# Freeing waits at the phase changes of a two-layer trunk, and moving takes and norms on VectorE

**Profiler page.** The page is one execution under the profiler, slowest core; times in us unless marked ns, Lnnn a source line. Parts: engine busy times, 40 slices in busy tenths (PEclk is TensorE's granted clock), DMA queues, the critical chain, the costliest instruction groups (busy, mean ns, idle before and its releaser), DMA issues.

```text
span 2483.9 us, 41230 instructions
## 1 busy us (share of the span) xinstructions
PE 2382.1 (96%) x16768; PEld 2307.9 (93%) x16768; DVE 1628.5 (66%) x2086; ACT 648.6 (26%) x1359; POOL 1071.9 (43%) x636
## 2 busy tenths in 40 slices
PE   6888989999999999999999999999999999999997
PEld 6777889989999999999988999998999999999995
DVE  7767943367766666666775553576766776666686
ACT  5334421154222122222223101114222221212223
POOL 5500034258444443444447533447644444444330
PEclk9899999999999999999999999999999999999998
DMA  7887941111111111111101111110111111111112
GB/s 299 292 298 260 313 151 44 35 35 60 43 46 49 44 42 43 51 51 52 43 31 44 62 50 43 51 35 28 59 52 43 51 43 48 46 45 41 43 35 76
DMA packets 79125, 197.27 MB, mean 79 GB/s; under 512 B 27376, under 2 KB 35056, under 8 KB 78832
## 3 DMA queue, kind: packets, MB, share of 16 engines
q1 hardware_dynamic: 62544, 154.13, 18.4%
q10 hardware_dynamic: 16416, 40.70, 4.7%
HBM read 175.57 MB, written 19.23 MB: 78 GB/s over the span
## 4 chain that ended last, share of the span: by engine, by line
PE 84%; DVE 7%; DVEq 3%; DMA 2%; ACT 2%; issue 2%; POOL 1%; POOLq 0%; SPq 0%; ACTq 0%
PE bank L719 16%; PE bank L721 16%; PE bank L720 16%; PE bank L1037 8%; PE bank L1039 8%; PE bank L1038 8%; PE bank L1026 1%; DMA ADA<-in_wada 1%; DVEq L2336 1%; PE bank L1028 1%; PE bank L1027 1%; PE bank L701 1%; PE bank L1201 1%; PE bank L1202 1%; PE bank L856 1%
## 5 line engine op out<-in xcount | busy, mean ns | idle before, releaser
L719 PE MATMUL bank<-HH,WH 128*128 128x344 f32 x2712 | 868.6, 320 | 0.0
L720 PE MATMUL bank<-HL,WH 128*128 128x344 f32 x2712 | 867.2, 320 | 0.0
L721 PE MATMUL bank<-HH,WL 128*128 128x344 f32 x2712 | 867.1, 320 | 0.0
L493 POOL TENSOR_TENSOR WH<-RAW,ZERO 128x1024 fp32r<-128x1024 f32 x178 | 365.8, 2055 | 1156.0 <-PE bank L721 524.9
L495 POOL TENSOR_TENSOR WL<-RAW,WH 128x1024 fp32r<-128x1024 f32 x178 | 507.0, 2848 | 14.0
L721 PEld LDWEIGHTS bank<-HH,WL 128*128 128x128 f32 x2712 | 510.5, 188 | 0.0
L719 PEld LDWEIGHTS bank<-HH,WH 128*128 128x128 f32 x2712 | 510.2, 188 | 0.0
L720 PEld LDWEIGHTS bank<-HL,WH 128*128 128x128 f32 x2712 | 510.1, 188 | 0.0
L2148 DVE SCALAR_TENSOR_TENSOR X<-bank,MOD,X 128x344 f32<-128x344 f32 (+1 forms) x480 | 273.8, 571 | 327.0 <-PE bank L1039 242.6
L1037 PE MATMUL bank<-GH,WH 128*128 128x344 f32 x1248 | 410.0, 329 | 12.6 <-DVE X L2172 7.5
L1039 PE MATMUL bank<-GH,WL 128*128 128x344 f32 x1248 | 401.7, 322 | 0.0
(11 more groups left out here) (357 smaller groups left out, 2736.8 us busy)
## 6 DMA issues: line engine op xcount, KB each, us to landing
RAW<-in_wstream SPq DMA_DIRECT2D x188, 512.0 KB, 3.3
ADA<-in_wada ACTq DMA_DIRECT2D x38, 1024.0 KB, 6.4
s_pack<-PKA SPq DMA_DIRECT2D x7, 832.0 KB, 7.0
PKA<-s_pack SPq DMA_DIRECT2D x10, 512.0 KB, 6.2
XRAW<-in_xT SPq DMA_DIRECT2D x8, 516.0 KB, 15.3
X<-in_xT SPq DMA_DIRECT2D x1, 4128.0 KB, 13.8
ADA<-in_wada SPq DMA_DIRECT2D x4, 1024.0 KB, 8.0
UALL<-in_wada SPq DMA_DIRECT2D x4, 1024.0 KB, 18.1
```

The costliest lines, as they stand in the source:

```text
L493: pool.tensor_tensor(WH[:, slot, :], RAW[:, slot % 2, :], bc(ZERO[:, :], [128, 1024]), ALU.add).then_inc(s_hi, 1)
L719: pe.matmul(o, wh, hh, start=k == 0, stop=False)
L720: pe.matmul(o, wh, hl, start=False, stop=False)
L721: m = pe.matmul(o, wl, hh, start=False, stop=k == KC - 1)
```

**Old kernel.**

- time, median of 3 runs: 2483.34 us (2482.96 to 2484.53)
- profiled execution, own time: 2485.72 us
- span of the profiled execution: 2483.9 us
- granted TensorE clock, mean: 0.986
- PE busy: 2382.1 us (96%)
- PEld busy: 2307.9 us (93%)
- DVE busy: 1628.5 us (66%)
- ACT busy: 648.6 us (26%)
- POOL busy: 1071.9 us (43%)
- PE's share of the chain that ended last: 84% (DVE 7%)

**Computes.**

```python
def short_conv_mixer(h, buf, w_in, conv_w, w_out):
    z = h @ w_in
    gate_b, gate_c, v = z[..., :D_CONV], z[..., D_CONV:2 * D_CONV], z[..., 2 * D_CONV:]
    conv_out, new_buf = causal_dwconv(gate_c * v, buf, conv_w)
    return (gate_b * conv_out) @ w_out, new_buf

def conv_ffn(h, buf, w_up, conv_w, conv_b, w_down):
    up = h @ w_up
    conv_out, new_buf = causal_dwconv(up, buf, conv_w)
    conv_out = conv_out + conv_b
    val, gate = conv_out[..., :D_FF], conv_out[..., D_FF:]
    return (jax.nn.gelu(gate) * val) @ w_down, new_buf

    # for each of the two layers
    x = layer_norm(ALPHA * x + gate[:, None, :] * m, p['ln_g'][i, 0], p['ln_b'][i, 0])
    h = modulate(x, shift, scale)
    f, fb = conv_ffn(h, ffn_buf[i], p['ffn_w_up'][i], p['ffn_conv_w'][i], p['ffn_conv_b'][i], p['ffn_w_down'][i])
    x = layer_norm(ALPHA * x + gate[:, None, :] * f, p['ln_g'][i, 1], p['ln_b'][i, 1])
```

**Change tried.**

- TensorE's unit of the second third waits for the first Newton operation of the last third, which has read the variance bank (new semaphore), instead of for the first half scaled.
- ScalarE's waits for the last low half of h (`s_h`) ahead of the evictions go. In the short convolution that wait, with the two stores of FFN state that follow it, moves into the call between its first and second chunk, right ahead of the wait for these stores.
- VectorE's wait for ScalarE's evictions (`s_ev`) ahead of the takes in an FFN goes; the takes keep their wait for the down item.
- In an FFN's last chunk two takes stand before the second convolution (`ahead`), one within it and two behind.
- In the norms at the tails, takes stand between the Newton operations, and the others move accordingly.

```diff
@@ -316,6 +316,7 @@
         s_sq = sem("half_squares_ready")
         s_var = sem("variance_done")
         s_sd = sem("inverse_deviation_ready")
+        s_nv = sem("variance_bank_read")
         s_xn = sem("half_normalized")
         s_smp = sem("sample_h_ready")
         s_hhi = sem("half_h_hi_ready")
@@ -1233,7 +1234,7 @@
                 pe.wait_ge(*h_ready(li, 1))
                 lows(0, 1)
                 lows(1, 1)
-                pe.wait_ge(s_xn, 2 * (3 * li + 2) + 1)
+                pe.wait_ge(s_nv, 3 * li + 3)
                 unit(2, 1)
                 pe.wait_ge(s_xn, 2 * (3 * li + 2) + 2)
                 unit(3, 1)
@@ -1715,15 +1716,13 @@
 
             layer_norm(0)
             act.wait_ge(s_late, 32)
-            act.wait_ge(s_h, 3)
             ffn(0, UP_F0, C_F0, 0)
             layer_norm(1)
 
-            act.wait_ge(s_h, H_DVE[1] + 2)
-            act.dma_start(fb[0], FB[:, :, :]).then_inc(s_fout, 16)
-            act.dma_start(fs1[0], STF[:, :, 1, :]).then_inc(s_fout, 16)
-
             def next_constants():
+                act.wait_ge(s_h, H_DVE[1] + 2)
+                act.dma_start(fb[0], FB[:, :, :]).then_inc(s_fout, 16)
+                act.dma_start(fs1[0], STF[:, :, 1, :]).then_inc(s_fout, 16)
                 act.wait_ge(s_fout, 32)
                 act.dma_start(CWF[:, :, :, :], cwf[1]).then_inc(s_late, 16)
                 act.dma_start(STF[:, :, :, :], stf[1]).then_inc(s_late, 16)
@@ -1731,7 +1730,6 @@
             short_conv(UP_SC, C_SC, next_constants)
             layer_norm(2)
             act.wait_ge(s_late, 64)
-            act.wait_ge(s_h, H_DVE[2] + 2)
             ffn(2, UP_F1, C_F1, FC)
             layer_norm(3)
 
@@ -2183,15 +2181,18 @@
                         x = X[:, 4 * h:4 * h + 4, cols[t]]
                         tt(x, x, bc(BK[MB[li][t]][:, 0:TH].unsqueeze(1), [128, 4, TH]), S_).then_inc(s_cent, 1)
 
-                def newton(t):
+                def newton(t, between=lambda: None):
 
                     r, y = LT[:, t % 2, :], BK[MB[li][t]][:, 0:TH]
                     dve.wait_ge(s_sd, 3 * li + t + 1)
-                    stt(y, BK[VB[li][t]][:, 0:TH], EPS, r, A, M)
+                    stt(y, BK[VB[li][t]][:, 0:TH], EPS, r, A, M).then_inc(s_nv, 1)
+                    between()
                     fence()
                     stt(y, y, -0.5, r, M, M)
+                    between()
                     fence()
                     stt(y, y, 1.5, r, A, M)
+                    between()
                     fence()
 
                 def scale(t, h):
@@ -2242,15 +2243,16 @@
                     take(24, 1, 4, 5)
                     center(0, (1,))
                     take(24, 1, 5, 8)
-                    take(32, 2, 0, 3)
-                    newton(0)
-                    take(32, 2, 3, 4)
+                    take(32, 2, 0, 2)
+                    rest = iter(range(2, 8))
+                    one = lambda: [take(32, 2, o, o + 1) for o in (next(rest),)]
+                    newton(0, one)
                     scale(0, 0)
-                    take(32, 2, 4, 5)
+                    one()
+                    one()
                     scale(0, 1)
-                    take(32, 2, 5, 7)
+                    one()
                     center(1, (0,))
-                    take(32, 2, 7, 8)
                     take(40, 2, 0, 1)
                     center(1, (1,))
                     take(40, 2, 1, 8)
@@ -2275,13 +2277,14 @@
                     center(0, (1,))
                     take(24, 2, 5, 8)
                     take(32, 1, 0, 4)
-                    newton(0)
-                    take(32, 1, 4, 5)
+                    rest = iter(range(4, 8))
+                    one = lambda: [take(32, 1, o, o + 1) for o in (next(rest),)]
+                    newton(0, one)
                     scale(0, 0)
-                    take(32, 1, 5, 6)
+                    one()
+                    take(40, 2, 0, 2)
                     scale(0, 1)
-                    take(32, 1, 6, 8)
-                    take(40, 2, 0, 6)
+                    take(40, 2, 2, 6)
                     center(1, (0,))
                     take(40, 2, 6, 7)
                     center(1, (1,))
@@ -2322,7 +2325,7 @@
                 dve.wait_ge(s_ghi, c_all)
                 tt(GL[:, slot, :], rows[0], GH[:, slot, :].bitcast(F32), S_).then_inc(s_g2, 1)
 
-            def ffn_conv(cc, u0, between=None, rows=CROWS[0], taken=(3, 6)):
+            def ffn_conv(cc, u0, between=None, rows=CROWS[0], taken=(3, 6), ahead=None):
 
                 cwr = CWF[:, :, :, :].rearrange("p a b c -> p (a b) c")
                 for i, vg in enumerate((1, 0)):
@@ -2330,6 +2333,8 @@
                     row = 2 * cc + vg
                     cw = [cwr[:, bass.ds(row, 1), i:i + 1].rearrange("p a b -> p (a b)") for i in range(2)]
                     st = [STF[:, bass.ds(row, 1), i, :].rearrange("p a b -> p (a b)") for i in range(2)]
+                    if vg == 0 and ahead:
+                        ahead()
                     dve.wait_ge(s_ev, 3 * u0 + taken[i] + 6 * cc)
                     stt(Tr[:, 0:SEQ], Ur[:, 1:1 + SEQ], cw[1], Tr[:, 0:SEQ], M, A)
                     stt(Tr[:, SEQ:NT], st[1], cw[1], Tr[:, SEQ:NT], M, A)
@@ -2364,9 +2369,6 @@
                 def two_groups(a, count):
                     for h in range(count):
                         ffn_work(4 * a + 2 + 2 * h, u0, c0, gel0, (2 + 2 * h) % 4)
-                        if h == 0:
-
-                            dve.wait_ge(s_ev, 3 * (u0 + 8) + 24 * a)
                         take_down(d0 + 48 * a + 24 * h, gsec)
                         ffn_work(4 * a + 3 + 2 * h, u0, c0, gel0, (3 + 2 * h) % 4)
 
@@ -2375,10 +2377,10 @@
                 two_groups(4, 1)
 
                 ffn_work(FC - 2, u0, c0, gel0, (FC - 2) % 4)
-                ffn_conv(FC - 1, u0, lambda: tail_take(li, 0, gsec, 0, 0, 2))
-                tail_take(li, 0, gsec, 0, 2, 4)
+                ffn_conv(FC - 1, u0, lambda: tail_take(li, 0, gsec, 0, 2, 3), ahead=lambda: tail_take(li, 0, gsec, 0, 0, 2))
+                tail_take(li, 0, gsec, 0, 3, 5)
                 ffn_product(FC - 1, gel0)
-                tail_take(li, 0, gsec, 0, 4, 8)
+                tail_take(li, 0, gsec, 0, 5, 8)
                 hidden_split(c0 + FC, (FC - 1) % 4)
                 ln_constants(li, li == 3)
                 tail_take(li, 8, gsec, 1, 0, 8)
```

**Forecast.** After the first 325 us TensorE was taken to set the end. Gains of 8.8 + 7.6 + 4 us less 6.8 us for the stores gave 13.6 us, so 2469.7 us; predicted 2470 us, 8 in 10 between 2462 and 2478.

**Outcome.** Change in run time: -0.94%.

The changed kernel takes 2462.14 us (median of 4 runs, 2461.58 to 2462.77) against 2483.94 us before (median of 4 runs; the 2483.34 us stated ahead is the median of the first three of them). The ratio is 0.9906 (95% interval 0.9894 to 0.9917): 0.94% faster, about 23 us by the ratio and 21.8 us by the medians. The spans of the two profiled executions differ by 24.1 us.

A forecast was written before the change was run, and what follows sets the result against it.

The forecast's parts named there:

- at the norms: After each norm: TensorE's 4.8 us wait for the normalized half vanishes, its 5.8 us wait before the last third shrinks; 7.6 us gained.
- its own last half of h still has to be ready, which I put at 3 us kept: Before the norms' last third: ScalarE evicts sooner but still needs its own half of h, so 3 of 5.8 us stay.
- First takes: Start of each FFN: without VectorE's wait for evictions, 2 x 2.6 us stalls and 1.8 us half clock each go, 8.8 us.
- Tails: FFN tails: of 7.5 us waits for takes, 4 us gained by takes ahead of the convolution and inside the Newton steps.
- The fear that the stalls would return two items later: FFN tails: two takes ahead delay the convolution by 1.2 us, so much of each 2.2 us stall should return later.
- The slower case: Whole kernel: new short stalls draw half clock, leaving 4 us gain against 6.9 + 1.8 us store loss; 2488 us, chance 0.03.
- Stores: Short convolution: ScalarE waits for the stores to land, about 2 us slack; 5 us lost plus 1.8 us by the clock.

**Why the forecast had the direction and not the size.**

The forecast was 2470 us, 8 in 10 between 2462 and 2478 us, by a sum of -13.6 us. Measured are 2462.14 us, at the very edge of that range; the ratio of 0.9906 makes 2460.0 us of the 2483.34 us from which the forecast started, below it. The change was worth 22 to 23 us.

What each part was worth is read from the traces: the start of the same matmul in two kernels is subtracted, and where the difference jumps, TensorE won or lost time. These steps are those of one execution of each kernel.

**Main cause of the outcome: at the norms TensorE no longer waits before the last third of the columns, nor for the scaled half ahead of it, and that was worth 13.6 us where 7.6 were forecast.** With ScalarE's three waits for the last low half and TensorE's three waits for the scaled half put back together, the kernel took 2475.28 us (ratio to the kernel before 0.9964 instead of 0.9906), and its trace lost 12.5 us at the norms against the changed kernel. The 1.1 us that are missing to 13.6 are as long as ScalarE's issue of the two stores, which stood at the second norm before (1335.40 to 1336.46 us below); half clock fell on another norm too, so that this explains them is not shown. The failed step of the forecast is "its own last half of h still has to be ready, which I put at 3 us kept": ScalarE was to start evicting sooner, but 3 of the 5.8 us that TensorE waited for these evictions were to stay. Nothing stayed; the 5.8 us vanished whole. No row was given for the 3 us, and the timeline of ScalarE in the kernel before shows that they were not there (start us, us, instruction, idle before it):

```profile
1326.71 4.59 ACT L1543 ACTIVATE HH<-X,LC 128x336 fp32r<-128x336 f32 x8 [3.45 <-DVE X L2200]
1335.40 0.37 ACTq L1723 DMA_DIRECT2D out_fb<-FB  x1
1335.81 0.65 ACTq L1724 DMA_DIRECT2D out_fs<-STF  x1
1336.57 0.81 ACT L1712 ACTIVATE ROWS<-bank 128x344 f32<-128x344 f32 x2 [5.27 <-issue]
```

TensorE there, its last matmul of the second third and its first of the last third:

```profile
1334.21 0.32 PE L1028 MATMUL bank<-HH,WL 128*128 128x344 f32 x1
1337.12 0.40 PE L1201 MATMUL bank<-HH,WH 128*128 128x344 f32 x1 [2.59 <-issue]
```

and ScalarE in the changed kernel:

```profile
1313.28 4.60 ACT L1544 ACTIVATE HH<-X,LC 128x336 fp32r<-128x336 f32 x8 [3.47 <-DVE X L2201]
1317.78 0.78 ACT L1713 ACTIVATE ROWS<-bank 128x344 f32<-128x344 f32 x2
```

All eight activations that make the high half of h (HH) of the last third were through at 1331.30 us. ScalarE then evicted nothing for 5.27 us, held by the wait for a low half that evicting doesn't read, and at the end by the issue of the two stores. TensorE was still at the two units of the second third until 1334.5 us, and even with these starting 1.6 us sooner h is ready before they end, and so are the two evictions, 0.81 us together. So both the half of h and the bank are there when TensorE arrives.

Of the 6.0 us that the forecast was short at the norms, 3.0 are this rest. The second part is the clock: the forecast gave the norms no clock term, yet the second norm had a granted clock of 0.94 over 30 us before, 1.8 us lost, and has 1.00 now; its step is 6.2 us for 4.2 us of waits. The last 1.2 us, steps somewhat longer than the waits at all three norms (3.3 us for 2.8, 4.1 us for 3.6), are not explained.

**The waits can't be priced one by one.** With ScalarE's waits alone back the loss was 15.6 us in the trace (waits of 10.2 us and half clock at all three norms), with TensorE's alone 5.6 us, with both 12.5 us. The forecast added the two waits (5.8 and 4.8 us) as they stood in the trace before. For these two, which stand in series on TensorE, that is right when both are removed: 10.6 us of waits went, with what the clock gave back. It would have been wrong for removing one.

**First takes: the mechanism right, the sum partly by luck.** The forecast was that VectorE's takes no longer wait for ScalarE's evictions, 8.8 us for two stalls of 2.6 us and 1.8 us of half clock each. The trace shows 7.2 us at the two stalls: 4.4 where the trace before had half clock, and 2.8 at the second, where its clock was 1.00 over 25 us. The 1.7 us more that came in the loops of the FFNs were not forecast and made up for the missing half clock. With only that wait put back the kernel took 2471.08 us (ratio 0.9941), and the steps of the trace cost 9.9 us.

**Tails: right to about a microsecond, by the trace.** The forecast was 4 us for takes ahead of the last convolution and between the steps of the norm. The waits for takes fell from 7.5 to 4.0 us and the steps of the trace sum to 5.2 us. The old order put back (2463.86 us) raised the waits to 7.9 us and cost 4.1 us in the steps; the time's interval (ratio 0.9906 to 0.9942) doesn't exclude zero. The fear that the stalls would return two items later held in small: at the first tail waits of 0.7, 0.6 and 0.4 us stand there now, for one of 2.2 us. The slower case, in which such new stalls draw half clock, did not come: the clock was 1.00 over both tails.

**Stores: the mechanism right, the size near because two errors offset each other.** The forecast was 6.8 us lost as ScalarE waits for the two stores of FFN state to land (5 of waiting, 1.8 by the clock). It is 5.8 us: 2.7 of waiting and about 3 by the clock, whose half-speed stretch was twice as long as assumed (7 us, not 3.6). The landing took 6.0 us instead of 6.9, and of the 6.25 us in which ScalarE evicted nothing only 2.7 reached TensorE, so the slack was 3.5 us and not 2. With the stores issued 8.6 us sooner in ScalarE's order all of it came back: 2456.92 us, ratio 0.9882, and TensorE busy for 25.00 of 25 us there.

In sum: forecast -8.8 - 7.6 - 4 + 6.8 = -13.6 us; by the trace -8.9 - 13.6 - 5.2 + 5.8 = -21.9 us, beside 2.2 us of scatter before 336 us, where nothing was changed.

**What to carry to other kernels.**

A wait that was written for a whole phase ("h is ready") is worth splitting by what each engine really reads: here three engines waited for results that the operation behind the wait didn't touch, and by the trace about 22 us came from that (13.6 at the norms, 8.9 at the takes) without any operation being removed. Before you price such a wait, find in the timeline when the remaining inputs were ready, on both sides; do not guess a rest. Two waits in series on one engine are to be priced together. And when a wait moves, look at what was issued behind it: here two stores whose landing had cost nothing kept ScalarE from evicting for 6.25 us once their issue had slid to just ahead of the wait for them, and TensorE lost 5.8 us by that.

**What the runs showed of the hardware that was not expected.**

The same stall of TensorE does not always bring half clock.

- FFN tails, a stall of 2.2 us at each: a granted clock of 0.91 in both stretches of one execution and 1.00 in both of another, with the old order of takes in each.
- First takes of the two FFNs, 2.6 us each: in the kernel before 0.91 over 20 us at the first and 1.00 over 25 us at the second; with the takes' wait put back 0.94 over 30 us and 0.93 over 25 us. Removing them gave 4.4 and 2.8 us; putting them back cost 4.2 us at each.
- Stores, 2.7 us: 0.86 over 25 us in the changed kernel, 0.93 with ScalarE's waits or with TensorE's wait back, and 1.00 with the old order of takes or the takes' wait back. Its whole price was 5.8 us, then 4.4 and 4.6 us, then 3.0 us.
- Norms: stalls of 3.1, 3.3 and 3.9 us, with ScalarE's waits back, all had it, in one execution. The pair of 1.6 and 2.0 us at the third norm left the clock at 1.00 over 35 us in the kernel before and at 0.96 over 38 us with both kinds of wait back.

So here a stall of 2 to 3 us cost between its own length and about twice that. In one execution each, two short stalls cost less than one long one: 9.4 us of waits in pairs cost 12.5 us, 10.2 us in single pieces 15.6 us. Whether the splitting kept the clock up or the execution did is not shown.
